# Four more row slots from idle weight buffers, and two from the memory's key buffer, for 512 gathered expert rows

## The chip, the cores and the metric

The program runs on one core of a Trainium2 chip. Its time is the device time of one execution in microseconds; lower is better. The engines named below are TensorE (PE in the rows, PEld its weight loads), VectorE (DVE), ScalarE (ACT), GpSimd (POOL) and SyncE (SP). Each runs its own list of instructions in order, and they meet at semaphores.

## The reference, cut to what matters

A transformer block with attention, convolution and a mixture of experts is followed by a second network (a recurrent layer in chunks, cross attention over a memory of 256 rows, a wide layer with squared ReLU, a pooling layer, cross attention and a wide layer again). All data are float32; there are 512 tokens of width 1024. The part that the change touches is the expert layer of the first block:

```python
idx = jnp.take_along_axis(cand_idx.reshape(...), pos, axis=-1)     # 8 heads x 16 experts per token
g = jax.nn.softmax(best, axis=-1)
ue = jnp.take(u_tab, idx, axis=0)                                  # tables of 16384 rows of 1024
ve = jnp.take(v_tab, idx, axis=0)
act = jax.nn.gelu(jnp.einsum('thkd,td->thk', ue, t), approximate=False)
return jnp.einsum('thk,thkd->td', (g * act), ve)
```

Every token picks 128 rows of each table, so that 512 x 128 x 8 KB = 537 MB are read. This reading is the largest piece of traffic in the kernel.

## The kernel before

**Picks.** The tokens lie in four tiles of 128, one token per partition. A *pick* is one of the 128 chosen experts for all tokens of one tile, so there are 512 picks (`NPICKS`). For each pick GpSimd issues one indirect DMA (`gather`, line 568) that brings 128 rows of 8 KB, 1 MB in all, into a *slot*: in each partition the row u (4 KB) and the row v (4 KB) of that token's expert. Then

- VectorE multiplies u with the token and sums (`expert_dot`, line 2155);
- ScalarE makes of it the weight (GELU, line 1454; gate, line 1458) and a diagonal matrix of weights (line 1466);
- TensorE multiplies the diagonal with v and adds up in PSUM (line 870 for picks 0 to 255, one after another; line 885 for the later ones, two together). Of picks 336 to 461 half are added by VectorE instead (`add_row`, line 2178).

A slot is free again when TensorE (`pick_used`) or VectorE (`pick_added`) has read v. GpSimd takes the gathers in order of the picks and waits before each one until the pick that had the slot before is through (`slot_left`).

**Slots.** `slot_uses` writes down for each pick which slot it takes, in rotation over a list of free ones. The list has eight to begin with: 4, 5, 7 and 8 lie where the convolution's and attention's split results were, and can be filled as soon as the first 32 experts are known; 0 to 3 lie over the split tokens of the query product (section `pq`, tiles 50 to 65 of the weight stream) and wait for its end. Slot 6 joins at pick 228, slot 9 at pick 300, and slot 7 leaves at pick 256 (`EARLY`). So there are 8 slots up to pick 227, then 9, 8 from pick 256, and 9 from pick 300.

**Two stretches.** Picks 0 to 255 (621 to 1284 us of the profile) run beside little else: the choice of further experts on VectorE (`top_keys`, `top_pairs`, `pick_experts`, unit by unit of 32 picks, 18 picks apart) and, from pick 96, sixteen products for the keys and values of the memory (`memk`, `memv`, into `mk` and `mv`, arena columns 8192 to 12287). Picks 256 to 511 (1284 to 2205 us) are mixed into the first half of the second network, the tiles `lstm0` to `xo1`: a table (`pick_ends`) says after which tile how many picks must be summed, and each engine's list has the picks at these places. About 1284 to 1340 us lies the norm ahead of `lstm0`, 1457 to 1565 `core0`, 1731 to 2062 `mlp0`, then `pool0`, `xq1` and `xo1`. TensorE's sum over pick 383 is turned at about 1742 us. After 2205 us no pick is left.

**Weights.** A stream of 408 weight tiles of 512 KB comes over SyncE's queue into a ring of four buffers `w32` (line 538); a tile is loaded when the one four before it has been used. Outside the range `DIRECT` (tiles 66 to 212, `memk` to `xo1`) each tile is also split into an upper and a lower part in `whi` and `wlo` (ScalarE line 1261, VectorE line 1780), four buffers each of 4 KB per partition. Inside `DIRECT` TensorE reads `w32` and the two split buffers hold nothing; the first tile behind it is split by `upper_after` four tiles ahead, beside the last norm of `xo1`.

Of the kernel before, what the change touches and what calls it, by code (L numbers as in the profile page):

```python
# [13 lines left out]
P = 128  # L14
D = 1024
KB = D // P
T = 512
TT = T // P
# [99 lines left out]
DIRECT = range(SECTIONS["memk"][0], SECTIONS["lstm1"][0])  # L118
# [4 lines left out]
def direct(n):  # L123

    return n in DIRECT or n in POOL_DIRECT
# [61 lines left out]
    return PICK_ENDS[n][gap] if n in PICK_ENDS else EARLY if n < SECTIONS["lstm0"][0] else NPICKS  # L187


SLOT_OPENS = {228: 6, 300: 9}  # L190


def slot_uses():

    free, slots = [4, 5, 7, 8, 0, 1, 2, 3], []
    for p in range(NPICKS):
        if p == EARLY:
            free.remove(7)
        if p in SLOT_OPENS:
            free.insert(0, SLOT_OPENS[p])  # L200
        slots.append(free.pop(0))
        free.append(slots[-1])
    before, uses, last = [], [], {}
    for p, slot in enumerate(slots):
        before.append(last.get(slot))
        uses.append(slots[:p + 1].count(slot))
        last[slot] = p
    return slots, before, uses


SLOT, SLOT_BEFORE, SLOT_USES = slot_uses()
ADD_LAG = 3


def on_dve(p):

    return 336 <= p < 462 and p // 2 % 2 == 1 and p % PICKS < PICKS - 4


ON_PE = [sum(not on_dve(q) for q in range(p)) for p in range(NPICKS + 1)]  # L220
ON_DVE = [p - ON_PE[p] for p in range(NPICKS + 1)]
# [12 lines left out]
    "probs_ready", "turned_copied", "turned", "conv_split", "merge_split", "keys_in", "key_scores_copied",  # L234
    "key_scores", "split2", "tokens_turned", "tokens_copied", "picked", "gates_ready", "dotted", "gelu_ready", "weighed",
    "diagonal", "pick_used", "pick_added", "peer_copied", "peer_turned", "experts_in0", "experts_in1", "experts_in2",
    "experts_in3", "experts_in4", "experts_in5", "experts_in6", "experts_in7", "experts_in8", "experts_in9", 
    "ident_ready",
    "rows_ready", "decay_turned", "floor_read", "max_spread", "lstm_weighted",
    "qk_ready", "head_rms_read", "decay_copied", "decay_arg", "floor_spread",  # L240
# [10 lines left out]
def build(nc, a, out):  # L251
    ctx = ExitStack()
    with ctx:
        def sb(name, shape, dt=F32):
            return ctx.enter_context(nc.sbuf_tensor(name, shape, dt))
# [3 lines left out]
        def sem(name):  # L259
            return sems[name]  # L260


        w32 = sb("w32", [P, RING, 1024])
        whi = sb("whi", [P, RING, KB, P], F32R)
        wlo = sb("wlo", [P, RING, KB, P], F32R)
        zeros = sb("zeros", [P, 1])
# [15 lines left out]
        def placed(name, shape, at, dt=F32):  # L282
            return nc.alloc_sbuf_tensor_at(name, shape, dt, offset=at)

        identr = placed("identr", [P, P], arena_at + 4 * 8192, F32R)[:, :]
        slots_all = placed("slots", [P, 8, 2 * D], split_at)
        xhi_h, xlo_h, yhi_h, ylo_h = (placed(name, [P, KB, H], split_at + 4 * (8192 + 2048 * j), F32R)
                                      for j, name in enumerate(("xhi_h", "xlo_h", "yhi_h", "ylo_h")))
# [18 lines left out]
        def ar(at, n):  # L307
            return arena[:, at:at + n]
# [44 lines left out]
        gates = const("sin")  # L353

        slots = [slots_all[:, j, :] for j in range(6)] + [flat_acc[:, 2048:4096]] + [slots_all[:, j, :] for j in (6, 7)]
        slots.append(ar(6144, 2 * D))

        def peer_tokens(t, r, half):
            place = slots[SLOT[PICKS * t + PICKS - 1]][:, r * D:(r + 1) * D]
# [74 lines left out]
        def first_tile(section):  # L434
            return SECTIONS[section][0]
# [31 lines left out]
        def mix_window(eng, step, k, half, pad, y, done):  # L467

            w = WINDOWS[k // 2]
            x, tail = xres[:, k, H * half:H * half + H], ptail[:, k, :]  # L470

            step(eng.tensor_tensor(pad[:, 0, 17:], x[:, 1:H], x[:, 0:H - 1], ALU.add))
            step(eng.tensor_tensor(pad[:, 0, 16:17], x[:, 0:1], tail[:, 15:16], ALU.add))
            step(eng.tensor_tensor(pad[:, 0, 1:16], tail[:, 1:16], tail[:, 0:15], ALU.add))
            step.settle()
            at, shift = 0, 2
            while shift < w:
                step(eng.tensor_tensor(pad[:, 1 - at, shift:], pad[:, at, shift:], pad[:, at, 0:16 + H - shift],
                                       ALU.add))
                step.settle()  # L480
                at, shift = 1 - at, 2 * shift
            if eng is nc.gpsimd:
                step(eng.tensor_scalar(y, pad[:, at, 16:], 1.0 / w, None, ALU.mult))
                step.settle()
                eng.tensor_tensor(y, y, x, ALU.subtract).then_inc(done, 1)
            elif half:
                eng.scalar_tensor_tensor(y, pad[:, at, 16:], 1.0 / w, x, ALU.mult, ALU.subtract).then_inc(done, 1)  # L487
            else:
                step(eng.scalar_tensor_tensor(y, pad[:, at, 16:], 1.0 / w, x, ALU.mult, ALU.subtract))
                c0 = _CONST["cnt"][0] + 16 * (k // 2)  # L490
                step.settle()
                step(eng.tensor_tensor(y[:, 0:16], pad[:, at, 16:32], consts[:, c0:c0 + 16], ALU.mult))
                step(eng.tensor_copy(tail, x[:, H - 16:]))
                step.settle()
                eng.tensor_tensor(y[:, 0:16], y[:, 0:16], x[:, 0:16], ALU.subtract).then_inc(done, 1)
# [53 lines left out]
        @block.gpsimd  # L549
        def _(pool):  # L550
            pool.memset(zeros[:, :], 0.0).then_inc(sem("zeros_set"), 1)
            pool.wait_ge(sem("zeros_set"), 1)

            n = first_tile("memk")

            def gather(p):
                if p % UNIT == 0:
                    pool.wait_ge(sem("picked"), p // UNIT + 1)
                slot, q = SLOT[p], SLOT_BEFORE[p]
                if q is None and slot < 4:  # L560
                    pool.wait_ge(tile_done, n)
                elif q is None and slot == 6:
                    pool.wait_ge(tile_done, SECTIONS["lstm0"][0])
                elif q is None and slot == 9:
                    pool.wait_ge(sem("picked"), UNITS)
                elif q is not None:
                    slot_left(q)
                pool.indirect_dma_start(  # L568
                    out=slots[slot], out_offset=None, in_=a["experts"],
                    in_offset=bass.IndirectOffsetOnAxis(ap=indices[:, p:p + 1], axis=0),  # L570
                ).then_inc(sem(f"experts_in{slot}"), 16)

            def slot_left(q):
                if q % PICKS == PICKS - 1:
                    pool.wait_ge(sem("peer_turned"), 2 * (q // PICKS) + 2)
                elif on_dve(q):
                    pool.wait_ge(sem("pick_added"), ON_DVE[q] + 1)
                else:
                    pool.wait_ge(sem("pick_used"), ON_PE[q] + 1)

            for p in range(NPICKS):
                gather(p)

            step = Steps(pool, "pool_step")
            ni = 6 + N3
            pool.wait_ge(sem("affine_done"), 8 * ni + 1)
            step(pool.memset(ppad_odd[:, :, 0:16], 0.0))
            step.settle()
            for k in POOL_ODD:
                pool.wait_ge(sem("affine_done"), 8 * ni + k + 1)  # L590
                mix_window(pool, step, k, 1, ppad_odd, y_h[:, k, :], sem("odd_pooled"))
# [657 lines left out]
        def _(act):  # L1249
            step = Steps(act, "act_step")  # L1250

            def upper_after(n, turn=0):

                n += RING
                if n >= NTILES or direct(n):
                    return
                s = n % RING
                act.wait_ge(w_loaded[s], turn * 64 + 16 * (n // RING + 1))
                if n >= RING:
                    act.wait_ge(tile_done, turn * 16 + (n + 1 - RING))  # L1260
                act.activation(whi[:, s, :, :].rearrange("p k n -> p (k n)"), w32[:, s, :], ACT.Copy)\  # L1261
                    .then_inc(sem("w_upper"), 1)
# [41 lines left out]
            for m in range(RING):  # L1304
                upper_after(m - RING)
# [5 lines left out]
            n, o = SECTIONS["in"]  # L1311
# [27 lines left out]
            for i in range(5):  # L1339
                raw(i, o + 1 + i)  # L1340
                upper_after(n + i)
# [7 lines left out]
            act.wait_ge(sem("values_turned"), 2)  # L1349
            act.activation(v_tok.rearrange("p t n -> p (t n)"), bank(7), ACT.Copy).then_inc(sem("values_copied"), 1)  # L1350
            upper_after(n + 5)

            def attn_exp(u):
# [41 lines left out]
            n, o = SECTIONS["gates"]  # L1395
# [18 lines left out]
            n, o = SECTIONS["pq"]  # L1414
# [70 lines left out]
            n, o = SECTIONS["memk"]  # L1485
# [255 lines left out]
            n, o = SECTIONS["mlp"]  # L1741
# [1061 lines left out]
```

## Time and profile before

| | us |
|---|---|
| median of 3 runs | 3196.02 (3193.46 to 3203.48) |
| the profiled execution | 3199.24 |
| its span, first to last instruction | 3197.4 |
| TensorE busy in it | 2771.9 |
| GpSimd busy in it | 585.4 |
| weight tiles and gathers: bytes read, mean rate | 784 MB, 246 GB/s |

The span is the time between the first and the last instruction of the profiled execution; some 1.8 us of its time lie outside. "Busy" of TensorE counts pipelined products whose ends are modelled, so that a busy TensorE can still have slack. [...]

### The profile page before, as it was taken

Reading aid. Unit: us, or ns where it says so; the run is one execution under the profiler, and the core shown is the slowest. Engines: PE = TensorE matmul, PEld = TensorE weight load, DVE = VectorE, ACT = ScalarE, POOL = GpSimd, SP = SyncE. Lnnn points to the kernel's source line nnn. Section 1 sums busy time; section 2 is a strip of 40 time slices with the busy share of each in tenths; the row PEclk is TensorE's granted clock in tenths of the full one; section 3 lists DMA queues with packets and bytes.
Section 4 is the critical chain, followed back from the end, with each engine's and each line's share of the span. In section 5 each row is a group of like instructions: output and inputs, shape, how many; then the busy total and the mean of one; then the engine's idle time right before and its main releaser. Section 6 shows DMA issues by size and latency. Waiting matters only on the chain. (4 is left out here: it accounts for less than half of the span.)

```text
span 3197.4 us, 39854 instructions
## 1 busy us (share of the span) xinstructions
PE 2771.9 (87%) x13380; PEld 2012.0 (63%) x13380; DVE 2136.4 (67%) x4563; ACT 1271.1 (40%) x2848; POOL 585.4 (18%) x531
## 2 busy tenths in 40 slices
PE   6999898887788887588988999697888997899998
PEld 6777787633344442255666777355877897778886
DVE  6784454388878876765686666865676878664445
ACT  3236423344434444465453222353543543332222
POOL 0000000144444445233232333230000000000000
PEclk9999899999999999799898999898898998899999
DMA  6531122599999999799798999994322453232221
GB/s 239 206 124 60 40 79 86 194 405 421 420 417 396 420 419 422 290 369 404 318 402 356 389 417 417 359 370 162 113 74 92 161 189 111 94 99 92 92 92 53
DMA packets 145014, 788.52 MB, mean 247 GB/s; under 512 B 15296, under 2 KB 18496, under 8 KB 79040
## 3 DMA queue, kind: packets, MB, share of 16 engines
q0 software_dynamic: 73728, 536.90, 41.2%
q1 hardware_dynamic: 65424, 229.90, 20.1%
q10 hardware_dynamic: 5680, 19.40, 1.7%
q8 instruction: 101, 1.65, 0.2%
q14 instruction: 81, 0.66, 0.1%
HBM read 784.05 MB, written 2.10 MB: 246 GB/s over the span
## 5 line engine op out<-in xcount | busy, mean ns | idle before, releaser
L568 POOL DMA_INDIRECT slots<-in_experts,consts x455 | 514.3, 1130 | 1460.7 <-DVE consts L2132 580.1
L2155 DVE SCALAR_TENSOR_TENSOR slots<-slots,work 128x1024 f32<-128x1024 f32 x455 | 557.3, 1225 | 207.6 <-DMA slots<-in_experts,consts 186.9
L870 PE MATMUL psum<-slots,acc 128*128 128x512 f32 x1008 | 488.4, 631 | 116.5 <-ACT acc L1466 112.2
L870 PEld LDWEIGHTS psum<-slots,acc 128*128 128x128 f32 x1008 | 192.3, 199 | 394.9 <-issue 196.2
L1780 DVE TENSOR_TENSOR wlo<-w,whi 128x1024 fp32r<-128x1024 f32 x259 | 314.4, 1219 | 84.5 <-ACT whi L1261 83.7
L1261 ACT ACTIVATE whi<-w 128x1024 fp32r<-128x1024 f32 x259 | 272.3, 1052 | 215.9 <-PE psum L616 210.0
L1454 ACT ACTIVATE consts<-consts 128x1 f32<-128x1 f32 x512 | 101.3, 198 | 435.4 <-DVE slots L2155 401.0
L885 PE MATMUL psum<-slots,consts 64*64 64x512 f32 x1240 | 211.2, 667 | 60.3 <-ACT consts L1466 60.1
L614 PE MATMUL psum<-xhi,whi 128*128 128x512 f32 x632 | 255.4, 404 | 1.9 <-DVE wlo L1780 1.9
L616 PE MATMUL psum<-xhi,wlo 128*128 128x512 f32 x632 | 250.5, 396 | 0.0
L615 PE MATMUL psum<-xlo,whi 128*128 128x512 f32 x632 | 250.5, 396 | 0.0
L601 PE MATMUL psum<-xres,w 128*128 128x256 f32 x1040 | 242.9, 390 | 2.8 <-DVE y_h L2517 2.8
L601 PEld LDWEIGHTS psum<-xres,w 128*128 128x128 f32 x1040 | 199.9, 195 | 53.1 <-issue 26.3
L601 PE MATMUL psum<-y_h,w 128*128 128x256 f32 x832 | 194.2, 391 | 13.8 <-DVE y_h L487 4.5
L601 PEld LDWEIGHTS psum<-y_h,w 128*128 128x128 f32 x832 | 159.6, 195 | 56.4 <-issue 32.5
L1458 ACT ACTIVATE consts<-consts 128x1 f32<-128x1 f32 x512 | 150.8, 295 | 17.6
L885 PEld LDWEIGHTS psum<-slots,consts 64*64 64x64 f32 x1240 | 53.9, 145 | 148.5 <-ACT consts L1466 78.3
L614 PEld LDWEIGHTS psum<-xhi,whi 128*128 128x128 f32 x632 | 119.2, 189 | 34.3 <-issue 7.1
L616 PEld LDWEIGHTS psum<-xhi,wlo 128*128 128x128 f32 x632 | 119.0, 188 | 29.1
L614 PE MATMUL psum<-xhi_h,whi 128*128 128x256 f32 x472 | 135.3, 287 | 2.0 <-DVE wlo L1780 2.0
L615 PEld LDWEIGHTS psum<-xlo,whi 128*128 128x128 f32 x632 | 119.2, 189 | 27.6 <-issue 0.5
L614 PE MATMUL psum<-yhi,whi 128*128 128x512 f32 (+1 forms) x336 | 134.2, 399 | 2.3 <-DVE ylo L1788 1.4
(349 smaller groups left out, 5392.7 us busy)
## 6 DMA issues: line engine op xcount, KB each, us to landing
w<-in_stream SPq DMA_DIRECT2D x408, 512.0 KB, 3.5
arena<-in_wmod SPq DMA_DIRECT2D x4, 2048.0 KB, 17.8
arena<-in_wmod ACTq DMA_DIRECT2D x8, 1024.0 KB, 6.1
acc<-in_wmod ACTq DMA_DIRECT2D x8, 1024.0 KB, 7.9
slots<-in_experts,consts POOLq DMA_INDIRECT x455, 13.4
xres<-in_xT SPq DMA_DIRECT2D x1, 2048.0 KB, 14.6
outT<-xres SPq DMA_DIRECT2D x8, 256.0 KB, 2.0
consts<-in_consts SPq DMA_DIRECT2D x1, 1088.0 KB, 5.1
```

What stands on the lines that cost most here:

```text
L568: pool.indirect_dma_start(out=slots[slot], out_offset=None, in_=a["experts"], in_offset=bass.IndirectOffsetOnAxis(ap=indices[:, p:p + 1], ...
L601: mm = pe.matmul(dst, w32[:, s, (w0 + j) * P:(w0 + j + 1) * P], x(k), start=(j == 0), stop=(j == len(ks) - 1))
L614: pe.matmul(dst, hi, xh(k), start=(j == 0), stop=False)
L615: pe.matmul(dst, hi, xl(k), start=False, stop=False)
L616: mm = pe.matmul(dst, lo, xh(k), start=False, stop=(j == len(ks) - 1))
L870: mm = pe.matmul(bank(6 + half), diag(p), v[:, half * T:(half + 1) * T], start=(c == 0), stop=(c == PICKS - 1))
L885: mm = pe.matmul(psum[to:to + 64, 4 + 2 * r + half, :], diag(q)[rows, :], slots[SLOT[q]][rows, D + half * T:D + (half + 1) * T], start=(c ...
L1261: act.activation(whi[:, s, :, :].rearrange("p k n -> p (k n)"), w32[:, s, :], ACT.Copy)\
L1454: act.activation(gelus[:, c:c + 1], inner[:, c:c + 1], ACT.Gelu).then_inc(sem("gelu_ready"), 1)
L1458: act.activation(weights[:, c:c + 1], gelus[:, c:c + 1], ACT.Copy, scale=gates[:, p:p + 1])\
L1780: dve.tensor_tensor(wlo[:, s, :, :].rearrange("p k n -> p (k n)"), w32[:, s, :], whi[:, s, :, :].rearrange("p k n -> p (k n)").bitcast(F32 ...
L2155: dve.scalar_tensor_tensor(u, u, 1.0, tokens[:, p // PICKS, :], ALU.mult, ALU.mult, accum_out=inner[:, c:c + 1]).then_inc(sem("dotted"), 1)
```

## The change

`slot_uses` begins with six more slots. Slots 10 and 11 lie on arena columns 8320 to 12415, over the later places of the memory's keys and values; they serve up to pick 71 and leave at `FIRST_PICKS` = 72. Slots 12 to 15 lie on `whi` and `wlo`; they serve up to pick 473 and leave at `SPLIT_PICKS` = 474. Each slot has a semaphore of its own for landings. The first gather into slot 10 waits until the tokens are turned and copied; those into 12 to 15 wait, as those into 0 to 3 do, for the end of `pq`. Before ScalarE splits the first tile behind `DIRECT`, it waits until the first 474 picks are through. The number of slots is then 14 up to pick 71, 12 to pick 227, 13 to 255, 12 to 299, 13 to 473, and 9 as before for the rest. No instruction is added but these waits; order of the picks, places of the sums and the weight stream stay.

```diff
+FIRST_PICKS, SPLIT_PICKS = 72, 474
 def slot_uses():
-    free, slots = [4, 5, 7, 8, 0, 1, 2, 3], []
+    free, slots = [4, 5, 7, 8, 10, 11, 0, 1, 2, 3, 12, 13, 14, 15], []
     for p in range(NPICKS):
+        if p == FIRST_PICKS:
+            for slot in (10, 11):
+                free.remove(slot)
         if p == EARLY:
             free.remove(7)
+        if p == SPLIT_PICKS:
+            for slot in (12, 13, 14, 15):
+                free.remove(slot)
...
         w32 = sb("w32", [P, RING, 1024])
+        split_slots_at = nc.sbuf_base
         whi = sb("whi", [P, RING, KB, P], F32R)
...
+        split_slots = placed("split_slots", [P, 4, 2 * D], split_slots_at)
...
-        slots.append(ar(6144, 2 * D))
+        slots += [ar(6144, 2 * D), ar(8320, 2 * D), ar(8320 + 2 * D, 2 * D)]
+        slots += [split_slots[:, j, :] for j in range(4)]
...
                 slot, q = SLOT[p], SLOT_BEFORE[p]
-                if q is None and slot < 4:
+                if q is None and (slot < 4 or slot >= 12):
                     pool.wait_ge(tile_done, n)
+                elif q is None and slot == 10:
+                    pool.wait_ge(sem("tokens_copied"), 2 * TT)
...
                 s = n % RING
+                if n == DIRECT.stop:
+                    act.wait_ge(sem("pick_used"), ON_PE[SPLIT_PICKS])
+                    act.wait_ge(sem("pick_added"), ON_DVE[SPLIT_PICKS])
                 act.wait_ge(w_loaded[s], turn * 64 + 16 * (n // RING + 1))
```

## Rows read from the trace of the kernel before

**Rows 1.** Page of the profile: engines, granted clock and DMA share in forty slices.

```profile
PE 2771.9 (87%) x13380; PEld 2012.0 (63%) x13380; DVE 2136.4 (67%) x4563; ACT 1271.1 (40%) x2848; POOL 585.4 (18%) x531
...
PEclk9999899999999999799898999898898998899999
DMA  6531122599999999799798999994322453232221
```

**Rows 2.** Windows: us, busy us and instructions per engine, clock, DMA share, GB/s.

```profile
582.00:600.00 18.00, 18.00 (x92) 14.98 (x90) 2.45 (x2) 5.48 (x8) 2.98 (x4) 1.00 0.81 321
600.00:616.00 16.00, 16.00 (x82) 13.34 (x81) 0.00 (x0) 2.82 (x5) 0.25 (x1) 1.00 0.00 1
616.00:640.00 24.00, 16.25 (x40) 7.24 (x38) 17.94 (x60) 10.92 (x30) 9.63 (x10) 0.86 0.95 370
640.00:660.00 20.00, 14.35 (x27) 5.63 (x27) 18.72 (x43) 10.54 (x31) 7.81 (x7) 0.83 0.91 362
660.00:940.00 280.00, 227.57 (x508) 97.80 (x507) 234.14 (x622) 119.44 (x372) 126.30 (x111) 0.95 1.01 420
940.00:980.00 40.00, 32.09 (x85) 16.03 (x85) 34.11 (x99) 16.25 (x49) 16.57 (x15) 0.91 0.92 364
...
1284.00:1340.00 56.00, 28.13 (x134) 13.39 (x135) 40.34 (x121) 21.04 (x59) 13.17 (x12) 0.73 0.67 263
...
1500.00:1580.00 80.00, 70.63 (x370) 46.66 (x366) 48.69 (x98) 37.97 (x92) 20.07 (x20) 0.89 0.77 304
...
1720.00:1780.00 60.00, 55.87 (x284) 42.26 (x285) 25.75 (x52) 20.03 (x64) 16.01 (x14) 0.85 0.79 305
...
1840.00:2020.00 180.00, 167.23 (x848) 129.16 (x846) 114.74 (x176) 42.55 (x148) 54.13 (x51) 1.00 1.02 417
```

**Rows 3.** Timeline of GpSimd, 560 to 660 us: start, length, gather, idle before.

```profile
580.95 1.23 POOL L568 DMA_INDIRECT slots<-in_experts,consts  x1 [580.11 <-DVE consts L2132]
...
584.97 0.93 POOL L568 DMA_INDIRECT slots<-in_experts,consts  x1 [0.31 <-issue]
615.75 0.94 POOL L568 DMA_INDIRECT slots<-in_experts,consts  x1 [29.85 <-PE psum L616]
```

**Rows 4.** The copies of the tokens, line 1425: shortest, median, longest ns; first, last start.

```profile
L1425 ACT ACTIVATE work<-psum x8: 592/598/607, 542.3 to 571.9; 128x512 f32<-128x512 f32 x8
```

**Rows 5.** Groups of VectorE, 620 to 1284 us: count, busy, mean ns, idle before.

```profile
L2155 DVE SCALAR_TENSOR_TENSOR slots<-slots,work 128x1024 f32<-128x1024 f32 x252 | 309.0, 1226 | 115.1 <-DMA slots<-in_experts,consts 104.4 <-issue 0.7
```

**Rows 6.** Windows, 560 to 1252 us: gathers alone, then dot products alone.

```profile
560.00:1252.00 692.00, 283.15 (x249) 0.96 0.95 389
...
560.00:1252.00 692.00, 298.81 (x485) 0.96 0.95 389
```

**Rows 7.** Timelines of GpSimd and of VectorE around 1252 us.

```profile
1252.33 1.56 POOL L568 DMA_INDIRECT slots<-in_experts,consts  x1 [0.93 <-issue]
...
1251.86 1.23 DVE L2155 SCALAR_TENSOR_TENSOR slots<-slots,work 128x1024 f32<-128x1024 f32 x1 [1.28 <-DMA slots<-in_experts,consts]
```

**Rows 8.** Timelines of VectorE, then of TensorE's weight loads, 1388 to 1416 us.

```profile
1395.82 1.23 DVE L2155 SCALAR_TENSOR_TENSOR slots<-slots,work 128x1024 f32<-128x1024 f32 x1 [2.47 <-DMA slots<-in_experts,consts]
...
1407.21 0.28 DVE L2349 TENSOR_SCALAR work<-consts 4x256 f32<-4x256 f32 x1 [8.25 <-ACT consts L1590]
...
1402.48 0.21 PEld L885 LDWEIGHTS psum<-slots,consts 64*64 64x64 f32 x8 [2.17 <-ACT consts L1466]
...
1414.27 0.18 PEld L885 LDWEIGHTS psum<-slots,consts 64*64 64x64 f32 x2 [6.60 <-ACT consts L1466]
```

**Rows 9.** Waits, 1840 to 2020 us: engine, waited for, us, times, longest.

```profile
DVE slots L2155 <- DMA slots<-in_experts,consts: 40.4, 26, 2.9
...
PEld psum L885 <- ACT consts L1466: 10.1, 6, 3.1
```

**Rows 10.** Weight tiles, 1780 to 2020 us.

```profile
DMA to landing us min/median/max: 4.6/8.6/9.9
```

**Rows 11.** Timeline of GpSimd, 2085 to 2108 us.

```profile
2100.41 1.01 POOL L568 DMA_INDIRECT slots<-in_experts,consts  x1 [7.22 <-PE psum L885]
```

More of the change, by code:

```diff
@@ L236 @@
     "diagonal", "pick_used", "pick_added", "peer_copied", "peer_turned", "experts_in0", "experts_in1", "experts_in2",
-    "experts_in3", "experts_in4", "experts_in5", "experts_in6", "experts_in7", "experts_in8", "experts_in9",
+    "experts_in3", "experts_in4", "experts_in5", "experts_in6", "experts_in7", "experts_in8", "experts_in9", "experts_in10", "experts_in11",
+    "experts_in12", "experts_in13", "experts_in14", "experts_in15",
     "ident_ready",
```

## The prediction

> **What bounds the kernel now.** I read the page first. TensorE is busy for 87% of the span, and the share of the DMA engines stands at 9 tenths in the slices between about 640 and 2160 us, with dips [rows 1]. That is the stretch in which the picks run, so I asked for windows of it. In 660 to 940 us the DMA share is 1.01 at 420 GB/s [rows 2]: the gathers run as fast as the engines carry them, and one of 1.049 MB takes 1.049 / 0.420 = 2.5 us. VectorE, the next in line, waits 104.4 us for landings before 1284 us [rows 5]. Up to pick 255 the transfer alone sets the pace, and the first stretch can only become shorter where the DMA engines stand still inside it or ahead of it.
>
> They do at three places [rows 2]. From 600 to 616 us nothing moves: the first four gathers are issued from 580.95 to 584.97 us, then GpSimd is idle for 29.85 us until TensorE ends the query product and frees the next four slots [rows 3]. In 616 to 660 us the share is 0.95 and then 0.91, and in 940 to 980 us, where the sum of pick 127 is copied and turned and slots come free late, it is 0.92.
>
> From 1284 us on TensorE mostly sets the end, with other work between the picks. The DMA engines are at 0.67 in 1284 to 1340 us, 0.77 in 1500 to 1580 us and 0.79 in 1720 to 1780 us, because all slots are full while the picks wait for their turn; in between they are at their limit, as in 1840 to 2020 us with 1.02 [rows 2]. So the second stretch alternates between full slots and late landings. The question is how many of the late landings reach TensorE. In 1840 to 2020 us VectorE waits 40.4 us for them, but TensorE's weight loads wait only 10.1 us for the diagonals that follow [rows 9], and TensorE is busy 167.2 of 180 us [rows 2]. At 1395.82 us a landing is late by 2.47 us; ScalarE's rows for VectorE come at 1407.21 us and TensorE waits 2.17 and 6.60 us for diagonals at 1402.48 and 1414.27 us [rows 8].
>
> **What limits the gathers in flight.** By 1252.0 us 249 gathers are issued; of the 485 instructions of line 2155 each product is followed by the read of its sum, so 243 products have begun [rows 6]. In this part every product begins as its row lands, so six gathers are in flight, though there are nine slots. The next one begins at 1252.33 us, 0.47 us after the product of 1251.86 us that a landing released, and the profile names no engine that freed a slot for it [rows 7]. I read this as a limit of seven in flight. [...] The sum below needs no more than that: at 1.01 more gathers in flight would bring nothing anyhow.
>
> **The change, part by part.**
>
> *Slots 10 and 11.* They can be filled right behind the first four gathers, from about 586 us, and both transfers fall into the 16 us in which nothing moves: 2 x 2.5 = 5.0 us of transfer leave the stretch that the transfers set. The added wait for the tokens costs nothing, since the last copy begins at 571.9 us and takes 0.6 us [rows 4], before the first gather. Only weight loads share the engines then, and TensorE reads tiles loaded long before. That the two slots leave at pick 72 costs nothing where the transfer sets the pace, because only a store is given back.
>
> *Slots 12 to 15 in the first stretch.* They open with slots 0 to 3 at 615.75 us. With 14 slots the engines find work through 616 to 660 us: 24 x (1.01 - 0.95) + 20 x (1.01 - 0.91) = 3.4 us. With 12 slots, four gathers or 10 us of transfer are issued before the late slots of 940 to 980 us: 40 x (1.01 - 0.92) = 3.6 us [rows 2]. First stretch together: 5.0 + 3.4 + 3.6 = 12.0 us. VectorE has the room for it by its 104.4 us of waiting. Bounds: 5.0 us if the store is eaten before it helps, 14 us if the ramps at both places also go.
>
> *Slots 12 to 15 in the second stretch.* At each of the three dips four more gathers, 4 x 2.5 = 10 us of transfer, can be taken early; the dips leave 56 x 0.33 = 18.5, 80 x 0.23 = 18.4 and 60 x 0.21 = 12.6 us free [rows 2], so each holds them. What it is worth is read from TensorE. For 1840 to 2020 us I take the 10.1 us that TensorE waits for diagonals; the four gathers in store cover just that. For 1395.82 us I take the 2.47 us of the landing; both gaps together, 8.8 us, are the upper end, since ScalarE's other work lies between. The other places I take at nothing, because TensorE comes to the picks later than their rows land. Lower end 0: the norms, which VectorE and ScalarE do between the sections, may take up what TensorE is given. Upper end 3 x 10 = 30 us, all that four slots can move at three dips.
>
> *The end of the picks.* From pick 474 there are nine slots as before. The gather at 2100.41 us waits 7.22 us for TensorE to free its slot [rows 11]; the new rotation gives it the same earlier pick, so nothing changes there but the whole shift. ScalarE's new wait, for pick 473, stands ahead of the first split behind `DIRECT`, beside the last norm of `xo1`. Behind it on ScalarE are the squares of that norm, and VectorE and TensorE wait for these. But the gather at 2100.41 us takes the slot of pick 478, so pick 473 is through by then, and the norm comes at the end of the picks, near 2205 us; the wait costs nothing, and would cost what the picks are late if that cover were gone.
>
> **The sum.** 12.0 + 2.5 + 10.1 = 24.6 us. From the profiled execution's 3199.24 us that gives 3174.6 us; the median of the runs is 3.2 us lower than that execution, so I forecast 3171 us. A measurement of this kernel can tell about 0.3%, 9.6 us, from no change.
>
> **The rivals.**
>
> *Only the first stretch gives* (0.20). The earlier rows of the second stretch wait in their slots because VectorE's and ScalarE's norms, not the landings, set the sections. For it: VectorE's 40.4 us of waiting shrink to 10.1 us at TensorE [rows 9]. Against it: in 1840 to 2020 us TensorE has no other long wait. 3196 - 12 = 3184 us.
>
> *All dips are filled and count* (0.08). TensorE's busy time has modelled ends, so more of the late landings may reach it than its gaps show. 3196 - 12 - 30 = 3154 us.
>
> *Hardly anything* (0.14). The limit of seven in flight is all that counts: the store is used up between the dips of the first stretch, and only the two gathers ahead of 616 us remain. 3196 - 5 = 3191 us, not to be told from no change.
>
> *The weight tiles come late* (0.08). In 1840 to 2020 us TensorE's 848 products are 41 tiles of 16 and 12 pairs of picks of 16, so a tile comes every 4.4 us and a load has three tiles' time, 13.2 us. The loads land after 8.6 us, at most 9.9 us [rows 10]. If they stood in line behind seven gathers, 7 x 2.5 = 17.5 us, TensorE would lose 4.3 us at each of 14 groups of three tiles, 60 us, against 25 us won: 3231 us. The point from which it decides is 13.2 us. Against it: here the DMA share is 1.02, gathers in flight are near the limit already, and the loads are at 8.6 us, half of what the line would give. [...]
>
> **How the numbers follow.** The forecast's case has 0.50, with its own range 3161 to 3180 us from the bounds above. The range reaches to the case of the first stretch alone and to most of the way to the largest one: 3156 to 3189 us, which leaves out the slow case, most of the one with 5 us and half of the largest. Faster by over 0.3% are the forecast's case, nearly all of the first-stretch case and the largest: 0.50 + 0.18 + 0.08 = 0.76. Within 0.3%: 0.14 + 0.02 = 0.16. Slower: 0.08.
>
> **What the profile will show.** If I am right: six gathers before the idle time at 600 us instead of four; a DMA share of 1.0 from 616 us without the dip at 940 to 980 us; the product of pick 255 at about 1272 instead of 1284 us; never more than seven gathers in flight; fuller DMA engines in the three dips; in `mlp0` less than 5 us of TensorE's waiting for diagonals; loads of weight tiles still at 8 to 10 us; the same time from the last pick to the end. I am wrong if VectorE rather than the transfer sets the pace of the first picks, if the late dips only move, or if TensorE begins to wait for weight tiles.

## The result and the profile after

| | before | after |
|---|---|---|
| median of 6 runs, us | 3197.54 (3193.46 to 3205.54) | 3178.87 (3171.87 to 3184.77) |
| the profiled execution, us | 3199.24 | 3171.87 |
| its span, us | 3197.4 | 3170.1 |

The ratio of after to before is 0.9919, with a 95% interval of 0.9897 to 0.9941. The kernel became faster. The medians stand 18.7 us apart, the two profiled executions 27.4 us. The medians' own ratio is 0.9942, just outside of the interval given for the ratio; why the two differ isn't shown, so the gain is 19 us by the medians, 26 us by the ratio, and known no better. The forecast was 3171 us with 3156 to 3189 us as its range; 3178.87 lies inside, 7.9 us above the forecast.

The page of the changed kernel, with the rows of [rows 1]:

```profile
PE 2755.9 (87%) x13380; PEld 2006.7 (63%) x13380; DVE 2135.5 (67%) x4563; ACT 1269.1 (40%) x2848; POOL 625.3 (20%) x531
...
PEclk9999899999999999799998999798998998899998
DMA  6531122599999999899898999883322453222221
```

TensorE's busy time is 16.0 us less although it does the same work, and the digits of the clock differ here and there: a warning for the comparison of two single executions. In the DMA row the two sevens, the slices that begin at about 1280 and 1520 us, have become eights.

Windows of the changed kernel, with the columns and stretches of [rows 2]:

```profile
582.00:600.00 18.00, 18.00 (x87) 14.84 (x86) 2.45 (x2) 4.63 (x7) 3.68 (x4) 1.00 0.97 400
600.00:616.00 16.00, 15.22 (x82) 12.72 (x80) 0.00 (x0) 3.59 (x6) 1.88 (x2) 1.00 0.06 11
616.00:640.00 24.00, 15.27 (x30) 6.40 (x30) 20.04 (x64) 11.06 (x32) 13.30 (x12) 0.86 1.01 405
640.00:660.00 20.00, 16.11 (x32) 6.33 (x31) 18.63 (x41) 10.82 (x32) 8.46 (x8) 0.83 1.02 421
660.00:940.00 280.00, 230.95 (x518) 99.92 (x516) 236.88 (x632) 120.07 (x375) 137.78 (x109) 0.95 1.01 421
940.00:980.00 40.00, 33.84 (x94) 18.42 (x95) 35.90 (x100) 17.11 (x56) 18.11 (x15) 0.91 1.01 420
...
1284.00:1340.00 56.00, 25.26 (x128) 11.54 (x120) 41.57 (x129) 22.39 (x63) 15.49 (x14) 0.74 0.76 296
1500.00:1580.00 80.00, 70.86 (x415) 47.11 (x416) 51.47 (x104) 37.08 (x99) 25.71 (x23) 1.00 0.86 346
1720.00:1780.00 60.00, 58.29 (x282) 48.52 (x283) 27.81 (x49) 13.50 (x47) 13.45 (x13) 0.86 0.80 309
1840.00:2020.00 180.00, 161.89 (x830) 120.69 (x832) 130.59 (x238) 50.05 (x167) 61.45 (x52) 0.95 1.02 418
```

The 18 us before 600 us are full now (0.97 against 0.81), there is no dip from 616 to 660 us or from 940 to 980 us, and the three dips of the second stretch are shallower by 0.09, 0.09 and 0.01; the work of the last comes some 20 us earlier now, so that window shows less of it. The timeline of GpSimd in the changed kernel, to be held against [rows 3]:

```profile
584.01 1.33 POOL L581 DMA_INDIRECT arena<-in_experts,consts  x1 [0.30 <-issue]
585.65 0.94 POOL L581 DMA_INDIRECT arena<-in_experts,consts  x1 [0.30 <-issue]
613.55 0.94 POOL L581 DMA_INDIRECT slots<-in_experts,consts  x1 [26.96 <-PE psum L629]
...
622.86 1.03 POOL L581 DMA_INDIRECT split_slots<-in_experts,consts  x1 [0.30 <-issue]
```

The fifth and the sixth gather, into slots 10 and 11, follow right behind the first four, and the four into the split buffers follow those into slots 0 to 3. For the gathers in flight, windows of the changed kernel of the gathers alone and then of the dot products alone, as in [rows 6], cut off at 1242 us:

```profile
560.00:1242.00 682.00, 317.91 (x249) 0.96 0.96 398
...
560.00:1242.00 682.00, 298.70 (x485) 0.96 0.96 398
```

249 gathers are issued and 243 products begun, six in flight as before, with 12 slots where there were nine. In the whole trace no gather begins with more than six others on their way.

Pick 249 isn't typical of the kernel before, which has nine slots only from pick 228 on. The gathers of picks 60 to 227, with eight slots, began there with 4.6 others on their way in the mean and took 13.7 us (median) from issue to landing; in the changed kernel they begin with 6.0 others and take 18.2 us. The pace is the same: from the landing of pick 60 to that of pick 254 it is 512.7 us before and 512.0 us after. So the new slots did put more in flight, and this alone brought nothing.

To see where the time went I took from the trace the end of each weight tile. "Middle" is from tile 82 (`lstm0` begins) to tile 131 (`mlp0` begins), "turn" is the turning of the last picks' sum, tile 212 to 213. All are us; the lines below the first two are experiments.

```
kernel                  tiles 65-82  middle 82-131  134-194 (mlp0)  turn   span
before                     724.8         390.9          257.3       40.7  3197.4
after                      717.6         379.7          246.6       40.7  3170.1
before once more           724.8         389.7          257.2       45.1  3198.2
after once more            717.4         390.2          246.6       46.6  3186.4
two slots, to pick 71      718.8         392.1          256.5       48.0  3206.6
first stretch only         717.3         393.7          256.5       48.0  3201.6
second stretch only        723.3         381.4          246.8       40.8  3188.0
split slots to pick 499    717.5         386.8          246.6       46.4  3178.1
two split slots, second    723.7         383.1          251.2       48.1  3195.8
scratch of 512             793.6         389.2          246.6       48.0  3267.9
scratch of 1152            713.6         386.5          246.6       48.0  3182.0
half rows from pick 256    721.0         389.0          246.6       48.0  3193.9
split slots 388 to 473     725.3         389.1          246.6       46.6  3192.5
split slots 256 to 387     724.7         384.5          255.9       46.8  3199.3
```

Two columns are firm: the first stretch (7.2 and 7.4 us shorter with the change, in two profiles of each kernel) and `mlp0` (10.7 and 10.6 us). The other two move by themselves, and so does the part from tile 213 to the end, which the change doesn't touch: it takes 947.1 to 957.6 us in these profiles.

### The profile page after: what moved, and what is told of

Its sections match the earlier page's. It is cut to its first block and busy times, and to the rows that moved or that the text cites. A ratio compares the mean times of both kernels' runs of the same rounds, so it can differ in the third digit from the quotient of the medians.

```text
span 3170.1 us, 39855 instructions
## 1 busy us (share of the span) xinstructions
PE 2755.9 (87%) x13380; PEld 2006.7 (63%) x13380; DVE 2135.5 (67%) x4563; ACT 1269.1 (40%) x2848; POOL 625.3 (20%) x531
## 3 DMA queue, kind: packets, MB, share of 16 engines
q0 software_dynamic: 73728, 536.90, 41.4%
## 5 line engine op out<-in xcount | busy, mean ns | idle before, releaser
L581 POOL DMA_INDIRECT slots<-in_experts,consts x312 | 374.1, 1199 | 1189.5 <-DVE consts L2148 577.9
L2171 DVE SCALAR_TENSOR_TENSOR slots<-slots,work 128x1024 f32<-128x1024 f32 x312 | 382.1, 1225 | 93.0 <-DMA slots<-in_experts,consts 80.8
L883 PE MATMUL psum<-slots,acc 128*128 128x512 f32 x652 | 317.9, 631 | 77.0 <-ACT acc L1482 77.0
L883 PEld LDWEIGHTS psum<-slots,acc 128*128 128x128 f32 x652 | 124.8, 200 | 255.7 <-issue 131.4
L581 POOL DMA_INDIRECT split_slots<-in_experts,consts x148 | 184.9, 1250 | 258.3 <-issue 92.8
L2171 DVE SCALAR_TENSOR_TENSOR split_slots<-split_slots,work 128x1024 f32<-128x1024 f32 x148 | 181.2, 1224 | 40.9 <-DMA split_slots<-in_experts,consts 34.6
L898 PE MATMUL psum<-slots,consts 64*64 64x512 f32 x936 | 164.2, 658 | 44.8 <-ACT consts L1482 44.8
L883 PE MATMUL psum<-split_slots,acc 128*128 128x512 f32 x320 | 153.8, 619 | 32.0 <-ACT acc L1482 27.9
## 6 DMA issues: line engine op xcount, KB each, us to landing
w<-in_stream SPq DMA_DIRECT2D x408, 512.0 KB, 3.6
```

The lines of the kernel that those rows point to most:

```text
L581: pool.indirect_dma_start(out=slots[slot], out_offset=None, in_=a["experts"], in_offset=bass.IndirectOffsetOnAxis(ap=indices[:, p:p + 1], ...
L883: mm = pe.matmul(bank(6 + half), diag(p), v[:, half * T:(half + 1) * T], start=(c == 0), stop=(c == PICKS - 1))
L898: mm = pe.matmul(psum[to:to + 64, 4 + 2 * r + half, :], diag(q)[rows, :], slots[SLOT[q]][rows, D + half * T:D + (half + 1) * T], start=(c ...
L2171: dve.scalar_tensor_tensor(u, u, 1.0, tokens[:, p // PICKS, :], ALU.mult, ALU.mult, accum_out=inner[:, c:c + 1]).then_inc(sem("dotted"), 1)
```

## The experiments

**One part of the change alone.** Only slots 10 and 11, with nothing else of the change:

```diff
-    free, slots = [4, 5, 7, 8, 10, 11, 0, 1, 2, 3, 12, 13, 14, 15], []
+    free, slots = [4, 5, 7, 8, 10, 11, 0, 1, 2, 3], []
```

> Of the six slots only 10 and 11 are there, up to pick 71; slots 12 to 15 are left out altogether. Store theory (two gathers move into the 16 us in which nothing moved, and the transfer sets the pace up to pick 255): the product of pick 255 comes 5 us earlier, tile 82 ends 5 us earlier than before, and that shift reaches the end unchanged, 0.9984 of the kernel before. The dip of DMA share at 940 to 980 us is back. Rival (VectorE sets the pace of the first picks): the two gathers only wait longer in their slots and the time is that of the kernel before, 1.000. Rival (a larger store pays, not the two early transfers): also about 1.000.

The ratio to the kernel before, as in all that follows, was 0.998 (0.9965 to 0.9995). Windows of this run:

```profile
600.00:616.00 16.00, 16.00 (x81) 13.30 (x80) 0.00 (x0) 2.61 (x5) 0.04 (x1) 1.00 0.11 44
...
640.00:660.00 20.00, 14.24 (x27) 5.63 (x27) 18.82 (x42) 10.36 (x30) 6.72 (x7) 0.83 0.92 372
...
940.00:980.00 40.00, 32.81 (x93) 17.08 (x92) 37.01 (x106) 16.52 (x51) 13.97 (x13) 0.96 0.96 380
```

Pick 40 lands 4.1 us, picks 60 to 128 land 4.7 to 4.9 us and pick 256 lands 5.0 us earlier than before: the 5.0 us of the forecast, with nothing lost up to there. The dip at 640 to 660 us is that of [rows 2] (0.92 against 0.91); the one at 940 to 980 us is there too, but less deep (0.96 against 0.92). At the end of this execution nothing is left of it: the span is 3206.6 us, since its turn took 48.0 in place of 40.7 us and the part behind the turn 5.5 us more than in the first profile of the kernel before.

All six slots, but the split ones leave at pick 256:

```diff
-FIRST_PICKS, SPLIT_PICKS = 72, 474
+FIRST_PICKS, SPLIT_PICKS = 72, EARLY
```

> All six slots in the first stretch, but slots 12 to 15 leave at pick 256 instead of 474, so the second stretch has 8 and 9 slots as before. Store theory: the first stretch is short by the 8 us that the changed kernel showed at pick 255, nothing more comes in the second, 0.9975 of the kernel before; the DMA engines fall to 0.67 to 0.8 in the three dips as before, and TensorE's waits for diagonals in mlp0 are back at about 10 us. Rival (the gain of the second stretch is only the first one's shift and a better granted clock): 0.992 as the changed kernel.

The ratio was 0.9968 (0.9952 to 0.9984). Picks 60 to 128 land 7.1 us earlier, picks 144 and 256 land 7.7 us earlier; tiles 65 to 82 take 717.3 us, as in the changed kernel. Two slots give about 5 us, the four of the split buffers some 2.5 us at 616 to 660 us, and the dip at 940 to 980 us 0.6 us at most, since 0.4 us are won between picks 128 and 144 with the two slots alone. `mlp0` takes 256.5 us, so the first stretch gives it nothing.

The split slots in the second stretch alone:

```diff
-    free, slots = [4, 5, 7, 8, 10, 11, 0, 1, 2, 3, 12, 13, 14, 15], []
+    free, slots = [4, 5, 7, 8, 0, 1, 2, 3], []
...
-        if p == FIRST_PICKS:
-            for slot in (10, 11):
-                free.remove(slot)
+        if p == EARLY:
+            free = [12, 13, 14, 15] + free
```

> Slots 10 and 11 are left out, and 12 to 15 open at pick 256 and leave at 474: the first stretch is as before. Store theory: nothing won up to tile 82, then 18 to 20 us by the end of xo1, 0.994 of the kernel before; with e2 the two parts add up to the changed kernel's 26 us. Rival (the early part is needed to fill the store for the later one): less than 10 us. Rival (granted clock): the gain in core0, 1470 to 1570 us, is there only where the clock of that window is 1.00.

The ratio was 0.9946 (0.9926 to 0.9966), and `mlp0` took 246.8 us. The two halves multiply to 0.9968 x 0.9946 = 0.9914, the whole change has 0.9919: within their intervals they add up.

**Which dip gives what.** The split slots only from pick 388, which is stored in the dip at 1720 to 1780 us, and only up to pick 387; both without slots 10 and 11:

```diff
-        if p == EARLY:
+        if p == 388:
             free = [12, 13, 14, 15] + free
```

> Four slots only from pick 388 to pick 473, that is for the dip at 1720 to 1780 us and mlp0 behind it. If each dip gives by itself what is stored in it, tiles 134 to 194 take 10 to 11 us less than before (257.3 us), as with four slots from pick 256 on, the sections ahead of it stay within the differences between executions, and the ratio is about 0.9965 (11 us). If a store has to be built up from pick 256 on, mlp0 gives less than 6 us and the ratio is 0.998 or more.

> Four slots only from pick 256 to pick 387. If late landings cost TensorE only the 2.5 us of my sum in this part, the ratio lies between 0.998 and 1.000 and mlp0 takes its 257.3 us as before. If the 9 us that the profiles of the changed kernel and of the second stretch alone show between the tiles 82 and 131 come from landings, the ratio is about 0.997, 9 us faster.

From pick 388 on the ratio was 0.9967 (0.9956 to 0.9979), 10.6 us, and `mlp0` took 246.6 us. The one dip ahead of `mlp0` is enough. Up to pick 387 the ratio was 0.9992 (0.9974 to 1.001), 2.6 us with an interval from 8.3 us faster to 3.2 us slower, and `mlp0` took 255.9 us. Its waits in that section (us in total, times, longest) are not far from those of [rows 9], 40.4 and 10.1 us:

```profile
DVE slots L2170 <- DMA slots<-in_experts,consts: 37.4, 26, 2.6
...
PEld psum L897 <- ACT consts L1481: 7.5, 5, 2.4
```

**How much store `mlp0` needs.** Two of the four split slots, in the second stretch alone (`free = [12, 13] + free`):

> Only slots 12 and 13, and only in the second stretch, from pick 256 to 473. Store theory: each dip takes two gathers early instead of four, 5 us of transfer, so in mlp0 (from the end of tile 134 to that of tile 194) about half of the 10.5 us that four slots won is won, 4 to 6 us, and 0.997 of the kernel before in all. Rival (any two slots more are enough, since only seven gathers are in flight): all of the 10.5 us in mlp0, 0.995. Rival (granted clock): nothing in mlp0, where the clock is 1.00.

The ratio was 0.9986 (0.9972 to 1.0). `mlp0` took 251.2 us, so it gained 6.1 us, of 10.7 us with four. Waits in it:

```profile
DVE slots L2170 <- DMA slots<-in_experts,consts: 15.5, 11, 2.5
...
PEld psum L897 <- ACT consts L1481: 4.6, 2, 2.7
```

VectorE's 40.4 us for rows in the plain slots are down to 15.5 us, and the 10.1 us of the weight loads to 4.6 us. Then the other end: from pick 256 on each gather (but the first into slot 9) brings half a row into the slots of the kernel before, so that landings are hardly ever late:

```diff
+                rows, table = slots[slot], a["experts"]
+                if p >= EARLY and q is not None:
+                    rows, table = rows[:, 0:D], table.rearrange("n (two d) -> (n two) d", two=2)
...
-                    out=slots[slot], out_offset=None, in_=a["experts"],
+                    out=rows, out_offset=None, in_=table,
```

> The kernel before, slots as before, but from pick 256 on each gather brings one half row of 4 KB instead of the row of 8 KB (a half row of the table taken with the same index, the v part of the slot keeps what is in it), so its sums differ from the reference's from tile 2 on. It shows what late landings cost in the second stretch at most. Store theory: a gather takes some 1.25 us of transfer instead of 2.5, landings are never late, and the whole of the second stretch wins about what the changed kernel won there, 20 us, 0.994 of the kernel before; TensorE's waits for diagonals in 1840 to 2020 us vanish. Rival (more was to be had from landings than four slots gave): 30 us or more, 0.990 or less. Rival (late landings do not reach TensorE, the gain is of the clock): 1.000.

The ratio was 0.996 (0.9944 to 0.9975). `mlp0` took 246.6 us, exactly as with four more slots. Windows over the section, first of this run, then of the run with slots from pick 388, then of the changed kernel and of the kernel before:

```profile
1758.00:2005.00 247.00, 247.00 (x1267) 190.78 (x1265) 167.40 (x264) 62.18 (x222) 80.59 (x74) 1.00 0.83 283
```

```profile
1757.00:2004.00 247.00, 247.00 (x1262) 190.72 (x1261) 163.50 (x257) 60.61 (x217) 81.49 (x70) 1.00 1.00 409
```

```profile
1741.00:1987.00 246.00, 246.00 (x1264) 190.76 (x1256) 166.66 (x264) 61.98 (x222) 81.11 (x71) 1.00 1.00 408
```

```profile
1760.00:2017.00 257.00, 247.20 (x1264) 190.22 (x1256) 166.76 (x261) 61.87 (x218) 80.01 (x74) 1.00 1.01 410
```

TensorE is busy in every microsecond of the section in the first three, and was for 247.2 of 257 us before. In the waits of the changed kernel over its window, and of the half rows over theirs, no wait of TensorE's weight loads for diagonals is left, of 10.1 us before. Whether the DMA engines are at 0.83 or at 1.00 makes no difference: with four slots of store, late landings cost nothing there, and there is nothing more to gain. In the middle, half of the bytes gave 389.0 us, against 390.9 and 389.7 us in the two profiles of the kernel before; but one profile of a section that moves by itself can't exclude a gain of some us there. For this run as a whole, with the first stretch unchanged up to pick 256, the ratio's interval is 8 to 18 us.

**More time for the split slots.** They leave at pick 500 (`SPLIT_PICKS = 500`):

> As the changed kernel, but slots 12 to 15 leave at pick 500 instead of 474, and ScalarE's wait ahead of the first split is for pick 499. Store theory: the product of pick 487, which waited for its landing after TensorE had freed its slot late, finds its row landed; TensorE's waits of 2.9 and 1.1 us for diagonals near the first tiles of xq1 go, 3 to 4 us less than the changed kernel, 0.991 of the kernel before. Rival (these waits come from VectorE's work between, not from landings): as the changed kernel. Rival (ScalarE's wait for pick 499 becomes late and holds up the last norm of xo1): slower than the changed kernel by 5 us or more, with idle time of ScalarE ahead of the first split.

The ratio was 0.9913 (0.9889 to 0.9937), not to be told from the change itself. The 3 to 4 us that were expected on top aren't shown, and the later wait of ScalarE cost nothing that can be seen.

**What limits the gathers in flight.** The changed kernel with half of its 1024 bytes of scratch for the indirect DMAs (`dynamic_dma_scratch_size=512`), and with 1152 bytes:

> The changed kernel with half the scratch for descriptors (dynamic_dma_scratch_size 512 instead of 1024), nothing else. [...] Rival (the limit of seven comes from elsewhere, from the DMA queue or from slots): still seven in flight and the same time.

> The changed kernel with dynamic_dma_scratch_size 1152, the most that fits. [...] Rival (the gathers in flight are what the stream lacks): 0.990 or less. [...]

With 512 bytes the ratio was 1.0184 (1.0161 to 1.0206), 2.7% above the changed kernel's. Windows of the gathers and of the dot products of this run, and one of all its work:

```profile
560.00:1242.00 682.00, 290.96 (x220) 0.95 0.93 354
...
560.00:1242.00 682.00, 267.78 (x434) 0.95 0.93 354
...
620.00:1240.00 620.00, 478.79 (x1131) 214.20 (x1132) 466.57 (x1247) 243.58 (x751) 281.55 (x212) 0.95 0.98 373
```

220 gathers are issued and 217 products begun: three in flight. The transfers run at 373 GB/s in place of the 420 GB/s of [rows 2], and the first stretch is 76 us longer than the changed kernel's. `mlp0` takes 246.6 us even so, with a store of 13 slots and only three gathers in flight. With 1152 bytes the ratio was 0.9936 (0.9916 to 0.9956), and again at most seven were in flight. Its first stretch is 3.9 us shorter than the changed kernel's (713.6 against 717.5 us), with as many in flight; the cause isn't shown, and one profile may not be enough.

So half of the scratch took four of the seven gathers out of flight, and the rival, still seven and the same time, falls. How the size becomes the number isn't shown. The page counts 73728 packets for the 512 gathers, 144 for each and in the mean nine on each of the 16 engines: three gathers are 27 of them per engine, seven are 63, and the 128 bytes from 1024 to 1152 let no eighth gather in.

**The same kernels once more.** Neither kernel was changed; only a second execution of each was profiled.

> The unchanged kernel before, profiled once more, to see which sections of it differ between two executions. The theory that the clock of TensorE, and not landings, made part of the gain between the tiles 82 and 131 expects that this section (390.9 us in the first profile of before) is another one by 2 to 6 us here, and that the turning of the last picks' sum (tiles 212 to 213, 40.7 us there) takes 48 us in one such execution or another. The mlp0 section (tiles 134 to 194, 257.3 us) is expected within 1.5 us. If landings set the middle, it stays within 1 us too.

> The unchanged changed kernel, profiled once more. In its first profile tiles 82 to 131 took 379.7 us, 134 to 194 246.6 us and 212 to 213 40.7 us. If the clock made part of the middle's gain, the middle is 3 to 7 us longer here (the kernel with the slots to pick 500, and the one with more scratch, which do the same there, took 386.8 and 386.5 us), while 134 to 194 stays within 1.5 us of 246.6 us. If landings made it, the middle stays at 379.7 us within 1 us.

The spans were 3198.2 and 3186.4 us. First stretch and `mlp0` came back within 0.2 us. The middle of the kernel before came back 1.2 us shorter, between its two expectations, and its turn 4.4 us longer. The middle of the changed kernel came back 10.5 us longer (390.2 against 379.7 us), more than the 3 to 7 us expected, and its turn 5.9 us longer. The window of 1500 to 1580 us of that second execution:

```profile
1500.00:1580.00 80.00, 72.29 (x381) 47.11 (x380) 49.04 (x97) 38.20 (x93) 19.50 (x20) 0.89 0.76 302
```

The clock is 0.89, as in [rows 2], where the first execution had 1.00. The last windows are those at the turn, first of the kernel before, then of the run with the first stretch only.

```profile
2200.00:2215.00 15.00, 12.19 (x95) 9.21 (x88) 4.18 (x7) 7.11 (x14) 0.00 (x0) 1.00 0.48 175
2215.00:2230.00 15.00, 4.22 (x31) 3.65 (x30) 11.32 (x34) 6.68 (x14) 0.00 (x0) 0.64 0.11 36
2230.00:2245.00 15.00, 10.12 (x52) 9.77 (x53) 9.98 (x31) 5.49 (x13) 0.00 (x0) 0.57 0.00 0
```

```profile
2200.00:2215.00 15.00, 12.16 (x64) 10.25 (x63) 2.74 (x5) 6.21 (x14) 0.00 (x0) 0.70 0.38 140
2215.00:2230.00 15.00, 8.80 (x40) 8.31 (x39) 7.60 (x22) 4.17 (x8) 0.00 (x0) 0.50 0.11 35
2230.00:2245.00 15.00, 6.08 (x26) 5.72 (x27) 11.17 (x36) 6.98 (x17) 0.00 (x0) 0.50 0.01 1
```

The turn begins at 2204.5 us in the kernel before and at 2201.3 us in the other run; it lies between the picks' last work and the next weight tiles, and TensorE has little to do in it. In the kernel before the clock is 1.00 up to 2215 us and falls while the turn is under way; in the other run it is 0.70 in the first window, then stays at 0.50, and the turn takes 48.0 in place of 40.7 us.

## Why the prediction was right, and where it was not

**Slots 10 and 11, 5.0 us.** Right: 5.0 us at pick 256 with these two alone.

**616 to 660 us, 3.4 us.** Nearly: some 2.5 us, the difference between 7.1 and 4.7 us at picks 60 to 128.

**940 to 980 us, 3.6 us.** Wrong in size: 0.6 us at most. The step "four gathers or 10 us of transfer are issued before the late slots: 40 x (1.01 - 0.92)" took the missing DMA share for lost time. The landings of picks 128 and 144 stand 43.9 us apart before and 43.3 us after, although when the gather of pick 137 was issued before, at 964.7 us, only one other was on its way. The DMA packets of the trace show where the missing share went. When pick 128 landed, the engines had already moved the bytes of 2.0 gathers more than had landed; when pick 136 landed, of 0.01. (The second profile of the kernel before has 2.02 and 0.01, the changed kernel 2.66 and 2.62.) Bytes of rows that haven't landed help no product. The late slots used up this lead, the share fell, and the landings went on nearly at their pace. So the first stretch gave 7.3 us, not 12.0.

**1395.82 us, 2.5 us, the other places nothing.** Not contradicted, but hardly measured: 2.6 us with the split slots up to pick 387 only, between 8.3 and -3.2 us. The reason that was given is borne out by the waits of 1340 to 1740 us, first of the changed kernel (and in its third row those for landings in `mlp0`), then of the kernel before:

```profile
PEld psum L898 <- ACT consts L1482: 39.6, 22, 6.6
...
DVE slots L2171 <- DMA slots<-in_experts,consts: 5.8, 3, 2.1
...
DVE arena L2171 <- DMA arena<-in_experts,consts: 1.4, 1, 1.4
```

```profile
PEld psum L885 <- ACT consts L1466: 40.7, 23, 6.6
...
DVE slots L2155 <- DMA slots<-in_experts,consts: 31.5, 20, 2.7
```

VectorE's wait for rows in the plain slots falls from 31.5 to 5.8 us, but the weight loads' wait for diagonals stays: 39.6 us against 40.7 us (37.2 against 41.1 us in the second profiles). So most of what the picks of these sections wait for isn't their rows, and earlier rows help them little. The 11.2 us that the middle is shorter in the first profile of the changed kernel can't be put down to the slots: the second profile of the same kernel has 0.7 us of them. What decides the clock between 1500 and 1580 us isn't shown. The six profiles with four split slots after pick 256 and scratch of 1024 or 1152 have a middle of 384.9 us in the mean, 379.7 to 390.2, and the five profiles with whole rows and scratch of 1024 that have none there 391.1 us, 389.1 to 393.7; that earlier rows make the better clock more frequent is possible, and stays open.

**`mlp0`, 10.1 us.** Right, and for the reason that was given: 10.6 to 10.7 us. The wait of the weight loads for diagonals [rows 9] was the right row to read, and neither the 40.4 us of VectorE nor the idle time of the DMA engines was. In the third row above VectorE waits once for a landing in the section, 1.4 us. The store runs down, and covers just the section, as forecast: pick 388 had landed 38.1 us before its product, pick 418 14.0 us, pick 442 5.2 us, pick 454 1.4 us, and pick 460 0.1 us. Before, it was 23.5 us at pick 388 and at most 0.1 us at picks 418 to 460. Four slots were just enough; two gave 6.1 us.

**The end of the picks, nothing.** Right: from tile 194 to tile 212 the two profiles of the changed kernel take 187.8 and 189.9 us, those of the kernel before 187.5 and 187.9 us. The gather that answers to [rows 11], for pick 487, waits for the same thing, some time less:

```profile
2070.09 1.02 POOL L581 DMA_INDIRECT slots<-in_experts,consts  x1 [6.04 <-PE psum L898]
```

**The sum.** By the parts it is 7.3 + 2.6 + 10.7 = 20.6 us where 12.0 + 2.5 + 10.1 = 24.6 us were forecast. The first stretch is 4.7 us short, 3.0 us of it at 940 to 980 us and 0.9 us at 616 to 660 us, and `mlp0` gives 0.6 us more. The medians give 18.7 us, the ratio of 0.9919 gives 26 us, with an interval of 19 to 33 us, and three ratios of parts (0.9968, 0.9992 and 0.9967) give 23.4 us. The ratios agree with the forecast's 24.6 us as well as with 20.6 us; only the sections tell the two apart. That the first measured execution, 3171.87 us, hits the 3171 us of the forecast is luck: it is the one with the middle of 379.7 us. And the forecast's own range of 3161 to 3180 us doesn't follow from its bounds: these are 5 to 14 us and 0 to 30 us, which make 3152 to 3191 us.

**The gathers in flight.** The limit of seven was read rightly. Up to pick 227 the new slots put more in flight all the same, 6.0 others in place of 4.6, as the result's section shows, and from pick 228 to 255 hardly more, 6.0 in place of 5.8. More in flight brought nothing, as forecast, and nothing in the sum hung on the limit.

**The rivals.** *Only the first stretch gives* falls with `mlp0`: 10.7 us are gained there, and the norms take nothing back. *All dips count*, 42 us in all, falls with the ratio of the change, whose interval ends at 33 us, and with that of half rows from pick 256 on, 18 us at most where it has 30. *Hardly anything* falls with the 7.3 us of the first stretch and with `mlp0`; its limit of seven in flight is real, but the store of landed rows works beside it. *The weight tiles come late* falls with the line of landings of weight tiles from 1760 to 1990 us, us from issue to landing:

```profile
DMA to landing us min/median/max: 4.2/8.8/10.4
```

The median was 8.6 us before [rows 10], and 8.8 us is far from the 13.2 us at which it would decide. Nor do the tiles stand in line behind all gathers in flight: in that section one lands after 8.8 us, and the gathers beside it take 22.9 us (median).

## What to carry to other kernels

A dip in the share of the DMA engines needn't be a loss of as much transfer time while transfers are in flight: look at the pace of the landings. Here the 16 us in which nothing moved were worth all that was put into them, 5.0 us, and a dip from 1.01 to 0.92 next to nothing. Store for early transfers was worth what the last consumer waits for in the section behind the dip: TensorE's wait for diagonals in `mlp0`, 10.1 us read and 10.7 us gained, where VectorE's waits for landings were 40.4 us. Before a gain is put down to a change, profile the same two kernels twice and compare by section: a section whose length differs between two executions of one kernel says nothing about a gain of that size.

## What the runs showed of the hardware

With 1024 and with 1152 bytes of scratch for the indirect DMAs at most seven gathers of 1.049 MB were in flight, with 512 bytes three. With three all transfers moved 373 GB/s from 620 to 1240 us, with seven, in the changed kernel, 419 GB/s. The time from issue to landing grew with the number in flight (over picks 60 to 227, medians of 8.2 us with at most three in the run with 512 bytes, of 13.7 us with 5.6 in the mean in the kernel before and of 18.2 us with seven in the changed kernel), and from 5.6 to seven the pace didn't change: 512.7 and 512.0 us from the landing of pick 60 to that of pick 254.

The engines were ahead of the landings: bytes of 2.0 to 2.7 gathers that hadn't landed had been moved when pick 128 landed, in two profiles of each kernel.

TensorE's granted clock at one place differed between executions of one kernel: in the two profiles of the changed kernel it was 1.00 and 0.89 over 1500 to 1580 us. Their turns took 40.7 and 46.6 us. The spans of these two profiles are 16.3 us apart, nearly as much as the change gives.
